# Ten weight slots instead of eight for the second mixture of experts

### Which function is being tuned?

```python
def second_mixture(x, gate_w, up_w, down_w, gates):   # gates: (256, 32), two non-zero in a row
    y = 0
    for e in range(32):
        h = silu(x @ gate_w[e]) * (x @ up_w[e])        # 1024 -> 256
        y = y + gates[:, e:e + 1] * (h @ down_w[e])    # 256 -> 1024
    return layer_norm_2(DEEPNORM_ALPHA * x + y)
```

### Which lines change?

The second mixture gets ten slots. The fourth early one consists of two halves: 2048 columns of the arena, and the last 2048 columns of the constants' buffer (the constants that are still read later have been put at its front). The tenth consists of `XT`, the transposed activations, and `GB`, the gains of the normalisations; it is filled when the router's products have read `XT`, and `GB` gets its last gains after the slot's last chunk has been read. A chunk in halves is two transfers of 1 MB. To make room, the merge's `zB` and `gtile` move into `Y`, and the group's buffers `PS2`, `PG2`, `HN2`, `HT2` and `YS2` become single (`PGT2` and `XG2` stay double), with the waits that this needs. As `XT` is overwritten, the conditional section turns the activations again.

```diff
+HALF_SLOT = SLOT // 2
...
+class Halves:
...
+    def parts(self, i):
+
+        slot, src = self.slots[i % len(self.slots)], self.plan[i][1]
+        if len(slot) == 1:
+            return [(slot[0], src)]
+        return [(slot[k], src[:, k * HALF_SLOT:(k + 1) * HALF_SLOT]) for k in range(2)]
...
-        zA, zB = ar(6144, 4, T), ar(9216, 4, T)
+        zA, zB = ar(6144, 4, T), Y[:, 0:1024].rearrange("p (i t) -> p i t", i=4)
         mT = ar(7168, 8, T)
-        gtile = [ar(9216 + 256 * i, T) for i in range(4)]
+        gtile = [Y[:, 1024 + 256 * i:1280 + 256 * i] for i in range(4)]
...
-        PS2, PG2 = [ar(o + 256 * i, 2, 128) for i in range(2)], [ar(o + 512 + 256 * i, 2, 128) for i in range(2)]
-        PGT2 = [ar(o + 1024 + 256 * i, 256) for i in range(2)]
-        XG2 = [ar(o + 1536 + 1024 * i, 8, 128) for i in range(2)]
-        HN2 = [ar(o + 3584 + 256 * i, 256) for i in range(2)]
-        HT2 = [ar(o + 4096 + 256 * i, 2, 128) for i in range(2)]
-        YS2 = [ar(o + 4608 + 1024 * i, 1024) for i in range(2)]
+        PS2, PG2 = [ar(o, 2, 128)] * 2, [ar(o + 256, 2, 128)] * 2
+        PGT2 = [ar(o + 512 + 256 * i, 256) for i in range(2)]
+        XG2 = [ar(o + 1024 + 1024 * i, 8, 128) for i in range(2)]
+        HN2 = [ar(o + 3072, 256)] * 2
+        HT2 = [ar(o + 3328, 2, 128)] * 2
+        YS2 = [ar(o + 3584, 1024)] * 2
...
-        late = [ar(24080 - (i + 1) * SLOT, SLOT) for i in range(4)]
-        ring2 = Chunks(plan2, late[0:3] + [slots1[where[n1 - RING + i]] for i in range(RING)] + late[3:], s_ring2)
+        late = [[ar(24080 - (i + 1) * SLOT, SLOT)] for i in range(3)]
+        late.append([ar(24080 - 3 * SLOT - HALF_SLOT, HALF_SLOT), CST[:, CT.shape[1] - HALF_SLOT:CT.shape[1]]])
+        late += [[slots1[where[n1 - RING + i]]] for i in range(RING)]
+        late += [[ar(24080 - 4 * SLOT - HALF_SLOT, SLOT)], [XT[:, :], GB[:, :]]]
...
             def select2(q):
                 i = q % 2
-                if q >= 2:
-                    v.wait_ge(*pgP.at((2, q - 2)))
+                if q:
+                    v.wait_ge(*pgP.at((2, q - 1)))
...
-                if q >= 2:
-                    v.wait_ge(*saP.at((2, q - 2, 1, 1)))
+                if q:
+                    v.wait_ge(*saP.at((2, q - 1, 1, 1)))
...
+            def load2(i):
+                for dst, src in ring2.parts(i):
+                    sp.dma_start(dst, src).then_inc(ring2.sem(i), 16)
...
             sp.wait_ge(*r3D.at((1, "out")))
-            for i in range(3):
-                sp.dma_start(ring2.dst(i), plan2[i][1]).then_inc(ring2.value[i][0], 16)
+            for i in range(4):
+                load2(i)
             chunks_to(n1)
             sp.wait_ge(*mgA.at(BESIDE[-1]))
             gains(4, GB[:, :])
             for i in range(RING):
                 sp.wait_ge(*plan[n1 - RING + i][3])
-                sp.dma_start(ring2.dst(3 + i), plan2[3 + i][1]).then_inc(ring2.value[3 + i][0], 16)
+                load2(4 + i)
             sp.wait_ge(*yP.at(("n4", 1, 1)))
-            sp.dma_start(ring2.dst(3 + RING), plan2[3 + RING][1]).then_inc(ring2.value[3 + RING][0], 16)
+            load2(4 + RING)
             normed("n4")
+            sp.wait_ge(*rtP.at(2))
+            load2(5 + RING)
+            ns = 6 + RING
+            for i in range(ns, len(plan2)):
+                sp.wait_ge(*plan2[i - ns][3])
+                load2(i)
+            sp.wait_ge(*plan2[max(i for i in range(len(plan2)) if i % ns == ns - 1)][3])
             gains(5, GB[:, :])
-            for i in range(4 + RING, len(plan2)):
-                sp.wait_ge(*plan2[i - 4 - RING][3])
-                sp.dma_start(ring2.dst(i), plan2[i][1]).then_inc(ring2.value[i][0], 16)
```

More of the change, by code:

```diff
@@ L49, in const_table @@
     parts["ones"] = np.ones((128, 128))
+    parts["su"] = p[:, None] < p[None, :]
+    parts["iota"] = np.broadcast_to(np.arange(128)[None, :], (128, 128))
+    parts["eps"] = np.full((128, 1), LN_EPS)
+    parts["epg"] = np.full((128, 1), GN_EPS)
     same = lambda n: (p[:, None] // n) == (p[None, :] // n)
@@ L64, in const_table @@
     parts["inv"] = inv[:, None]
-    parts["eps"] = np.full((128, 1), LN_EPS)
-    parts["epg"] = np.full((128, 1), GN_EPS)
     i = p[:, None]
@@ L86, in const_table @@
     parts["cmask"] = (j // 16 % 2) == (i // 64)
-    parts["su"] = (i < j)
     parts["reset"] = np.broadcast_to((np.arange(256)[None, :] % 64 != 0) * 1.0, (128, 256))
-    parts["iota"] = np.broadcast_to(np.arange(128)[None, :], (128, 128))
     cols, at, off = [], 0, {}
@@ L168, in take, with __init__, sem, there @@
         return self.dst(i), self.value[i]
+class Halves:
+    def __init__(self, plan, slots, sems, base):
+        self.plan, self.slots, self.sems, self.base, self.taken = plan, slots, sems, base, 0
+    def parts(self, i):
[3 more added lines that the diff above has]
+        return [(slot[k], src[:, k * HALF_SLOT:(k + 1) * HALF_SLOT]) for k in range(2)]
+    def sem(self, i):
+        return self.sems[i % len(self.slots)]
+    def there(self, i):
+        n = len(self.slots)
+        return self.sem(i), self.base[i % n] + 16 * len(self.slots[i % n]) * (i // n + 1)
+    def take(self, name):
+        i = self.taken
+        assert self.plan[i][0] == name, (self.plan[i][0], name)
+        self.taken += 1
+        slot = self.slots[i % len(self.slots)]
+        if len(slot) == 1:
+            slot = [slot[0][:, 0:HALF_SLOT], slot[0][:, HALF_SLOT:SLOT]]
+        return slot, self.there(i)
 def weave(a, b, na, nb):
@@ L353, in build @@
         s_ring = [sem(f"s_ring{i}") for i in range(RING)]
-        s_ring2 = [sem(f"s_late{i}") for i in range(4 + RING)]
+        s_ring2 = [sem(f"s_late{i}") for i in range(6)]
+        oxP, oxA = sig("o2_turned", INST), sig("o2_turned_out", INST)
         DV, A, G = Own(sem("dve_own")), Own(sem("act_own")), Own(sem("pool_own"))
@@ L514, in build @@
         ring = Chunks(plan, slots1, s_ring, where)
-        late = [ar(24080 - (i + 1) * SLOT, SLOT) for i in range(4)]
-        ring2 = Chunks(plan2, late[0:3] + [slots1[where[n1 - RING + i]] for i in range(RING)] + late[3:], s_ring2)
+        late = [[ar(24080 - (i + 1) * SLOT, SLOT)] for i in range(3)]
+        late.append([ar(24080 - 3 * SLOT - HALF_SLOT, HALF_SLOT), CST[:, CT.shape[1] - HALF_SLOT:CT.shape[1]]])
+        late += [[slots1[where[n1 - RING + i]]] for i in range(RING)]
+        late += [[ar(24080 - 4 * SLOT - HALF_SLOT, SLOT)], [XT[:, :], GB[:, :]]]
+        last = [where[n1 - RING + i] for i in range(RING)]
+        base = [0] * 4 + [max(n_ for s_, n_ in ring.value if s_ is s_ring[k]) for k in last] + [0] * 2
+        ring2 = Halves(plan2, late, s_ring2[0:4] + [s_ring[k] for k in last] + s_ring2[4:], base)
         def section(tag, plan_, ne, nf, kin, kout, G_, by_dim):
@@ L1090, in tensor_program, with turned_again @@
             scatter(1, NE1 - 1, PGT, YS)
+            def turned_again():
+                for k, (tt, h) in enumerate(INST):
+                    for jj in range(4):
+                        j = 4 * h + jj
+                        ins = pe.transpose(PB[4 + k][:, jj * 128:jj * 128 + 128], x3[:, tt, j * 128:(j + 1) * 128], ident)
+                    ins.then_inc(*oxP.up((tt, h)))
+                pe.wait_ge(*oxA.at((1, 1)))
             def overflow(s, flag, n, last):
@@ L1099, in overflow @@
                         pe.wait_ge(bars[n - 1], 4)
+                        if n == 2:
+                            turned_again()
                         for e in range(s.ne):
@@ L1522, in tensor_program @@
                     pe.wait_ge(*at)
-                    w4 = w.rearrange("p (k j n) -> p k j n", k=2, j=4)
+                    w4 = [a.rearrange("p (j n) -> p j n", j=4) for a in w]
                     for kk in range(2):
@@ L1526, in tensor_program @@
                         for j in range(4):
-                            ins = pe.matmul(PB[b][32 * j:32 * j + 32, :], XG2[i][:, k, 32 * j:32 * j + 32], w4[:, kk, j, :], start=k == 0, stop=k == 7)
+                            ins = pe.matmul(PB[b][32 * j:32 * j + 32, :], XG2[i][:, k, 32 * j:32 * j + 32], w4[kk][:, j, :], start=k == 0, stop=k == 7)
                     ins.then_inc(*inP.up((2, q, ci)))
@@ L1542, in tensor_program @@
                 for f in range(2):
-                    w3 = take("e2out", 4, ring2)
+                    w, at = ring2.take("e2out")
+                    pe.wait_ge(*at)
+                    w4 = [a.rearrange("p (j n) -> p j n", j=2) for a in w]
                     for h in range(2):
                         for j in range(4):
-                            ins = pe.matmul(PB[h][32 * j:32 * j + 32, :], HT2[i][:, f, 32 * j:32 * j + 32], w3[:, j, h * 512:(h + 1) * 512],
+                            ins = pe.matmul(PB[h][32 * j:32 * j + 32, :], HT2[i][:, f, 32 * j:32 * j + 32], w4[j // 2][:, j % 2, h * 512:(h + 1) * 512],
                                             start=f == 0, stop=f == 1)
@@ L1800, in gathered @@
                     v.wait_ge(*gaP.at((m, e, q)))
```

(19 more changed lines are left out.)

### Where does the old version spend its time?

How to read it: one execution, slowest core, us unless ns; L and a number is a source line. 1 busy time by engine, 2 the same in 40 slices (tenths; PEclk the granted TensorE clock), 3 DMA queues, 4 the chain that set the end, 5 groups by cost and what they waited for, 6 DMA issues and landing times.

```text
span 2045.1 us, 48115 instructions
## 1 busy us (share of the span) xinstructions
PE 1918.6 (94%) x22390; PEld 1515.1 (74%) x22390; DVE 516.3 (25%) x1215; ACT 248.3 (12%) x633; POOL 156.6 (8%) x303
## 2 busy tenths in 40 slices
PE   7999999999999999999999999989999999988765
PEld 6768885667599999998999898977757778653321
DVE  1541000223410101010100101027664433332223
ACT  2321000032110000000000000012223212110000
POOL 0000000100008200000000000035440000000000
PEclk9999999999999999999999999999989999999988
DMA  7224443422388998999898989851301008569995
GB/s 293 95 83 185 165 152 117 164 104 97 141 315 348 368 367 341 365 345 364 318 400 316 379 326 389 334 234 41 124 21 63 33 33 336 202 282 428 428 426 245
DMA packets 49042, 499.28 MB, mean 244 GB/s; under 512 B 5544, under 2 KB 14272, under 8 KB 15552
## 3 DMA queue, kind: packets, MB, share of 16 engines
q1 hardware_dynamic: 38704, 490.11, 60.6%
q10 hardware_dynamic: 10128, 5.97, 1.0%
HBM read 494.99 MB, written 1.05 MB: 243 GB/s over the span
## 4 chain that ended last, share of the span: by engine, by line
PE 85%; DMA 8%; DVE 4%; issue 2%; ACT 0%; ACTq 0%; SPq 0%; DVEq 0%
PE pb L1066 23%; PE pb L1085 11%; PE pb L722 10%; PE pb L731 7%; PE pb L727 4%; PE pb L795 4%; DMA arena<-in_e2in 3%; PE pb L962 3%; PE pb L1211 2%; PE pb L1500 2%; PE pb L1234 2%; DMA arena<-in_e2out 2%; PE pb L857 2%; PE pb L1007 2%; DMA ringbuf<-in_e2in 1%
## 5 line engine op out<-in xcount | busy, mean ns | idle before, releaser
L1066 PE MATMUL pb<-arena,ringbuf 128*64 128x80 f32 (+1 forms) x9856 | 479.2, 240 | 3.4 <-issue 2.6
L1066 PEld LDWEIGHTS pb<-arena,ringbuf 128*64 128x64 f32 (+1 forms) x9856 | 463.2, 145 | 22.0 <-issue 7.7
L1085 PE MATMUL pb<-arena,ringbuf 128*64 128x80 f32 (+1 forms) x4928 | 232.6, 239 | 10.1 <-issue 9.9
L1085 PEld LDWEIGHTS pb<-arena,ringbuf 128*64 128x64 f32 (+1 forms) x4928 | 228.3, 145 | 14.1 <-issue 12.1
L1560 DVE TENSOR_TENSOR arena<-arena,pb 128x160 f32<-128x160 f32 (+3 forms) x154 | 58.1, 377 | 701.8 <-ACT arena L2536 433.3
L722 PE MATMUL pb<-XT,ringbuf 128*128 128x256 f32 (+2 forms) x1104 | 200.1, 343 | 0.8 <-ACT XT L2354 0.8
L722 PEld LDWEIGHTS pb<-XT,ringbuf 128*128 128x128 f32 (+1 forms) x1104 | 178.5, 189 | 22.0 <-issue 2.0
L2354 ACT ACTIVATE arena<-pb 128x256 f32<-128x256 f32 (+5 forms) x164 | 68.8, 438 | 444.3 <-PE pb L1085 113.9
L731 PE MATMUL pb<-arena 64*64 64x64 f32 (+4 forms) x664 | 106.6, 323 | 6.5 <-DVE Y L1560 4.0
L2536 ACT ACTIVATE arena<-pb 128x160 f32<-128x160 f32 x88 | 26.8, 304 | 584.9 <-PE pb L1066 584.8
L731 PEld LDWEIGHTS pb<-arena 64*64 64x64 f32 (+4 forms) x664 | 52.1, 152 | 58.0 <-issue 30.2
(11 more groups left out here) (353 smaller groups left out, 1902.0 us busy)
## 6 DMA issues: line engine op xcount, KB each, us to landing
ringbuf<-in_ein SPq DMA_DIRECT2D x88, 2048.0 KB, 10.5
ringbuf<-in_eout SPq DMA_DIRECT2D x64, 1408.0 KB, 7.8
arena<-in_e2in SPq DMA_DIRECT2D x16, 2048.0 KB, 28.0
ringbuf<-in_e2in SPq DMA_DIRECT2D x16, 2048.0 KB, 29.4
ringbuf<-in_fin SPq DMA_DIRECT2D x11, 2048.0 KB, 8.5
ringbuf<-in_e2out SPq DMA_DIRECT2D x8, 2048.0 KB, 34.5
arena<-in_e2out SPq DMA_DIRECT2D x8, 2048.0 KB, 35.9
ringbuf<-in_wo SPq DMA_DIRECT2D x6, 2048.0 KB, 8.6
```

The lines of the kernel that those rows point to most:

```text
L1066: ins = pe.matmul(PB[b][h_, t * C1:(t + 1) * C1], w3[:, k, t * 128 + h_.start:t * 128 + h_.stop], XG[e % 2][:, k, :], start=k == 0, stop=k ...
L1085: ins = pe.matmul(PB[d // 4][h_, (d % 4) * C1:(d % 4 + 1) * C1], w3[:, f, h_], HT[:, f, :], start=f == 0, stop=f == 21)
```

### What were the times without the change?

| quantity | value |
| --- | --- |
| median of three runs | 2047.67 us |
| profiled execution, its own time | 2046.94 us |
| its span | 2045.1 us |
| mean granted TensorE clock | 0.985 of full |
| TensorE busy over the span | 94% |
| HBM read | 494.99 MB |
| chain that ended last, whole span | PE 85%, DMA 8%, DVE 4% |
| first product with the second mixture's weights | 1820.63 us |
| landing that the last weights' product waits for | 2022.47 us |

### What did the forecast say?

The prediction took the second mixture to be bound by its weight stream at 427 GB/s, not by TensorE. Two chunks fewer in the stream, 2 x 4.91 = 9.8 us, gave 2047.67 - 9.8 = 2037.9 us; predicted 2038, range 2033 to 2044.

### What happened to the run time?

About level: a run takes 0.45% less time than it did.

The kernel after takes 2038.61 us (median of four runs, 2037.14 to 2040.73) against 2048.61 us before (median of four, 2043.23 to 2052.13). The ratio is 0.9955, with a 95% interval of 0.9934 to 0.9975: some 9 us faster.

The account below looks back on a forecast made before the run.

Parts of the forecast that it names:

- the tail behind the last landing: End of the kernel, after the last weights land: the tail of 22.6 us stays.
- the gain of each chunk: Second mixture's weight stream: each of two chunks landing ahead saves 4.91 us at 427 GB/s, 9.8 us in all.
- The merge ahead: Merge, 1700 to 1740 us: the fourth early chunk delays what is queued behind it by 4.9 us; slack absorbs it.
- The tenth chunk: Before the stream: issued at 1807.8 us, lands near 1816, with the engines idle from 1815 to 1822.
- The displaced gains: Stream's tail: 1 MB of gains goes 2.5 us behind the last chunk, needed 11.6 us after it.
- The single buffers: Second mixture's groups: released a whole group before next use, as a group needs 20.4 us of TensorE against 29.4 of stream.
- The way to the slower side: Saturated stream: seven half-slot refills each cost 2.3 us more, 16 us, giving 2054 us; slower by over 0.3%: 0.04.

### Why was the prediction right?

**The cause.** At the end of the kernel the weights of the second mixture set the pace (the DMA engines are 1.01 busy there, at 427 GB/s), and the change lets two more of its 48 chunks of 2 MB land ahead of that stretch, while the DMA engines would rest. With ten slots but the two extra ones filled only once the stream had started, the kernel took 2047.82 us, ratio 0.9987 to the kernel before (interval 0.9973 to 1.0001); with them filled ahead it took 2038.61 us, ratio 0.9955, and a kernel timed beside the late one, which fills them ahead and moves all chunks in halves, took 2040.48 us, ratio 0.9950. Nine slots took 2043.11 us, in between. Eight slots with all the other edits took 2048.24 us in the same job, so the two extra slots, filled late, are worth 0.4 us: more slots gain nothing that these runs resolve, and bytes moved into idle time gain most of their transfer time.

**The size.** The forecast was two chunks at 4.91 us each, 9.8 us in all, from a rate of 427 GB/s, with the tail behind the last landing unchanged. From the first product with these weights to the landing of the last chunk the profiles have 201.8 us before, 197.3 us with nine slots and 192.7 us with ten: 4.5 us for the first extra chunk and 4.6 us for the second, 9.1 us together. The tail behind that landing did stay, at 22.64 us against 22.63. The term that was a little too large is the gain of each chunk: before, 40 chunks took 199.9 us from the first issue of the stream to the last landing, 5.00 us each, and after, 38 took 190.8 us, 5.02 us each. Two chunks fewer are worth 10.0 us at that price, and the 38 others give 0.9 us back. The window over the saturated part shows the same, with 426 GB/s and not 427. The refills in halves account for some 0.5 us of this, by an estimate from the kernel that moves all chunks in halves (194.8 us to the last landing against 192.7, for 31 more refills in halves, is 0.07 us each, and there are seven of them here); the rest is open.

That the median, 2038.61 us, came within 1 us of the forecast is in part luck: the median of the kernel before had itself moved from 2047.67 to 2048.61 us, and the interval of the ratio, 0.9934 to 0.9975, is 4 us wide to either side.

**The end of the chain moved.** Before, the last wait for weights on the chain was for the last chunk. With ten slots it is for chunk 45, the last one with gate and up weights, two before the end. It landed at 2006.47 us, and TensorE has 12.3 us of work behind it; the last two chunks land 9.8 us behind it and the last one's product takes 2.0 us, 11.8 us. So TensorE ends 0.5 us later than the last landing alone would have it. The tail is as long as before all the same, since what follows the last product took 20.1 us in this profile and not 20.6.

**The last products run slow.** These windows of the kernel after stand around that wait for chunk 45 (us, then the busy us of TensorE, its weight loads, VectorE, ScalarE and GpSimd, the granted clock, the DMA share, GB/s):

```profile
1995.00:2000.00 5.00, 2.75 (x24) 0.42 (x16) 0.00 (x0) 0.00 (x0) 0.00 (x0) 1.00 1.03 433
2000.00:2005.00 5.00, 3.39 (x16) 0.59 (x16) 0.00 (x0) 0.00 (x0) 0.00 (x0) 0.57 1.01 429
2005.00:2010.00 5.00, 3.74 (x20) 0.59 (x16) 0.00 (x0) 0.00 (x0) 0.00 (x0) 0.50 1.00 426
2010.00:2015.00 5.00, 4.60 (x14) 1.76 (x10) 3.07 (x5) 0.75 (x2) 0.00 (x0) 0.91 0.97 413
2015.00:2020.00 5.00, 3.91 (x33) 1.24 (x34) 0.80 (x2) 1.07 (x3) 0.00 (x0) 1.00 0.40 167
```

TensorE had been waiting for chunks (busy 2.75 of the 5 us before 2000), and the granted clock stood at 0.50, the lower of its two levels (1.2 GHz). The 16 products of chunk 45 took 3.64 us. With nine slots, 16 such products at the full clock (2.4 GHz) took 1.76 us. By an estimate from these two, the 12.3 us would have been 10.4 us at the full clock, and the last landing would have set the end: the low clock cost at most the 0.5 us above. The Trainium skill, page "TensorE: Matmul & The Clock Gate", Part 1 on the clock gate, has it that the clock is set by how busy TensorE has been lately; the trace agrees, with 0.57 and 0.50 behind the stretch in which TensorE was busy 2.75 of 5 us, and 1.00 again from 2015 us on.

**The merge ahead was not held up.** The prediction had the fourth early chunk delay what is queued behind it by 4.9 us, and TensorE not feel it. From 1700 to 1750 us TensorE was busy 50.00 of 50 us before and after, while the rate rose from 344 to 363 GB/s. From the transfers issued just ahead of the early chunks (1700.14 us before, 1703.03 after) to the first product with these weights it is 120.5 us in both.

**The tenth chunk lands in time.** It was forecast to land near 1816 us. It was issued at 1810.8 us and its second half landed at 1820.6, in an execution that by then ran 2.9 us late: 1817.7 us on the forecast's scale, 1.7 us later than forecast. The first transfer of the stream was issued at 1825.5 us, 4.9 us behind it, so the whole chunk still fell into idle time.

**The displaced gains were in time.** The gains of the last normalisation, 1 MB that now follows the last chunk, were forecast to land 2.5 us behind it. They landed at 2018.7 us, 2.4 us behind it, and the first step that uses them starts at 2028.13 us.

**The single buffers cost nothing.** Eight slots with all the other edits took 201.8 us from the first product to the last landing, as before, and 224.2 us to the end of the span, against 224.5. With ten slots, where four groups run before the first wait for weights, the third group still starts 20.4 us behind the second, as before. In total the kernel with eight slots took 2048.24 us, ratio 0.9982 (0.9969 to 0.9994). Whether the other edits are worth some 2 us ahead of the mixture is open; its profile reached the mixture later (1825.92 us) than that before (1820.63), and from the `in_up` transfers just ahead of the early chunks to the mixture it took the same 120.5 us, so no trace shows such a gain.

**The way to the slower side.** The prediction priced it at 2.3 us for each refill in halves. With all chunks moved in halves the kernel took 2040.48 us and the stream ran at 421 GB/s against 426. From the first product to the end of the span that is 2.6 us for 31 more refills in halves, 0.08 us each. The Trainium skill's page "DMA: Bandwidth & Descriptors", section "Bandwidth", has 341 GB/s for a transfer of 1 MB and 425 for one of 16 MB, measured on transfers issued from GpSimd. An estimate from that table, with its 16 MB standing in for the whole chunks of 2 MB, is that halves cost up to a fifth of the rate. The measurement decides otherwise for this case: 421 GB/s for transfers of 1 MB issued from SyncE with many of them queued.

### What carries over to other kernels?

Where a stage is bound by its weight stream, count the bytes that are still to move when the stream starts, divide by the rate in the profile's windows, and look for idle DMA time just ahead of it: each chunk moved there is worth nearly its transfer time (4.5 us of 4.9 for 2 MB here). More slots that are filled only after the start gained nothing measurable here (ratio 0.9987, interval 0.9973 to 1.0001). A slot may be pieced together from two dead buffers; halves of 1 MB cost 1% of the rate in a full queue here (421 against 426 GB/s).

### What was not expected of the hardware?

An issue of a transfer on SyncE can take many times its usual 0.33 us. In the kernel before, with eight slots, all 40 issues of the stream take 0.33 us. These are the issues of the kernel after from 1815 us on (queue, transfer, count: ns min/median/max, first and last start):

```profile
L2938 SPq DMA_DIRECT2D arena<-in_e2out x7: 327/328/8482, 1825.5 to 1943.3; - x7
L2938 SPq DMA_DIRECT2D ringbuf<-in_e2out x6: 328/1722/8103, 1845.3 to 1969.5; - x6
L2938 SPq DMA_DIRECT2D cst<-in_e2in x3: 437/4245/7940, 1831.0 to 1956.2; - x3
```

And the same with nine slots:

```profile
L2938 SPq DMA_DIRECT2D ringbuf<-in_e2in x10: 327/328/2683, 1839.7 to 1964.8; - x10
L2938 SPq DMA_DIRECT2D arena<-in_e2out x8: 327/328/2584, 1825.0 to 1978.0; - x8
```

With nine slots an issue takes up to 2.7 us, with ten up to 8.5 us, and when all chunks go in halves more than half of the issues take 1.8 us or more. The likeliest reading is that the queue takes on only so much, and an issue beyond that waits for room; what the limit counts was not tried. A landing came up to 47.1 us after its issue. No cost of it shows: the DMA share stayed at 1.01 in the windows of the stream. A short transfer issued from SyncE and needed soon would, by this reading, have to wait behind it; that was not tried.
